# Sixteen extra keys multiplied with full rows, and two transform tables loaded by another engine

### Which function is being tuned?

```python
proj = jnp.einsum('bld,de->ble', u, w_in[i])           # 16 meta tokens + 1024 tokens
f_in, f_gate, q, k, v, a_gate = jnp.split(proj, SPLIT_POINTS, axis=-1)
# Fourier branch: fftn over tokens and channels, real part, mixed, gated
fr = jnp.real(jnp.fft.fftn(f, axes=(1, 3), norm='ortho'))
out = jnp.einsum('blgc,gcd->blgd', fr, w_fmix) + b_fmix
f_out = ... * jax.nn.silu(f_gate)
# attention branch: 8 query heads, 2 key heads, 64 channels, 1040 keys
s = jnp.einsum('bkgqd,bksd->bkgqs', q_blk, k) * (HEAD_DIM ** -0.5)
p = jax.nn.softmax(s, axis=-1)
return jnp.einsum('bkgqs,bksd->bkgqd', p, v)           # 1024 keys and the 16 meta keys
```

### Which lines change?

The last step of the value products reads all 128 rows of `VS1` and `PMT`, in which rows 32 to 127 are zero. GpSimd writes the zeros once, ahead of attention. `ct` and `st` move to other addresses over the low parts of x, and the sync engine asks for them when the last gate projection has read those parts. Other buffers (`pth`, `ptl`, `vs1`) move to make room.

```diff
--- before.py
+++ after.py
@@ -238,8 +238,8 @@
         WXL = [at(f"wxl{j}", [P, 1024], F32R, 174.75 + 4 * j) for j in range(2)]
 
 
-        CT = at("ct", [P, 6, NK], F32, 68.25)
-        ST = at("st", [P, 6, NK], F32, 74.5)
+        CT = at("ct", [P, 6, NK], F32, 59.5)
+        ST = at("st", [P, 6, NK], F32, 65.59375)
         F2 = [at(f"f2{a}", [P, 4, 4 * P + 2 * NREM], F32, 92 + 8.25 * a) for a in range(2)]
         FE = at("fe", [P, 4, NM + 1], F32, 137.5)
         FO = at("fo", [P, 4, NM + 1], F32, 146)
@@ -252,16 +252,16 @@
         PSB = at("psb", [P, NL], F32, 162.75)
 
 
-        PTH = [at(f"pth{j}", [P, 8, HALF], F32R, (27, 68.25)[j]) for j in range(2)]
-        PTL = [at(f"ptl{j}", [P, 8, HALF], F32R, (43, 84.25)[j]) for j in range(2)]
+        PTH = [at(f"pth{j}", [P, 8, HALF], F32R, (27, 59)[j]) for j in range(2)]
+        PTL = [at(f"ptl{j}", [P, 8, HALF], F32R, (43, 75)[j]) for j in range(2)]
         PM = [at(f"pm{j}", [P, 4, META], F32, 205.75 + 0.25 * j) for j in range(2)]
         KEYS = [at(f"keys{j}", [P, 2, 1056], F32R, 137.5 + 8.25 * j) for j in range(2)]
         KHH = [k[:, 0, 0:L] for k in KEYS]
         KLL = [k[:, 1, 0:L] for k in KEYS]
         PMR = at("pmr", [P, 4, P], F32R, 203.5)
         PMX = at("pmx", [P, 4, P], F32, 203.5)
-        PMT = at("pmt", [2 * META, HALF], F32R, 108.5)
-        VS1 = [at(f"vs1{j}", [P, 9, P], F32R, 59 + 4.625 * j) for j in range(2)]
+        PMT = at("pmt", [P, HALF], F32R, 108.5)
+        VS1 = [at(f"vs1{j}", [P, 9, P], F32R, 91 + 4.625 * j) for j in range(2)]
         QST = [at(f"qst{j}", [P, T], F32R, (199, 101.25)[j]) for j in range(2)]
         PB = [at(f"pb{j}", [P, T], F32, (154.75, 158.75, 112.75, 116.75)[j]) for j in range(4)]
         SMC = at("smc", [P, 2, 4 * META], F32, 203)
@@ -444,7 +444,7 @@
             return (vec if on_vector(s) else pooled).on(("split", s))
 
         def project(e, s, blocks, xh, xl, outs, name, hi=None, lo=None, m=P, used=True, between=None, total=None, n=0,
-                    low_last=False):
+                    low_last=False, read=()):
 
 
             high, low = weights_of(s)
@@ -466,6 +466,8 @@
                     t = e.matmul(o, lhsT=weights[:, blk * P:blk * P + m], rhs=xx(kt, c0, cn), start=n == 0,
                                  stop=n == total - 1, skip_group_check=True)
                 n += 1
+                if pas == 1 and kt in read:
+                    t.then_inc(*psum.up(("x low read", kt)))
             if n == total:
                 t.then_inc(*(psum.up(name, ("used", s)) if used else psum.up(name)))
 
@@ -881,7 +883,7 @@
                 e.wait_ge(*acted.on(("head in", 3 + m)))
             else:
                 e.wait_ge(*vec.on(("gate", m - 2)))
-            project(e, S_IN1 + 10 + m, full, xh, xl, halves(p), ("gate", m))
+            project(e, S_IN1 + 10 + m, full, xh, xl, halves(p), ("gate", m), read=(1, 2) if m == KT - 1 else ())
 
         def act_gate(e, m):
 
@@ -912,10 +914,11 @@
                              skip_group_check=True)
             t.then_inc(*psum.up("mixes"))
 
-        def act_fourier_loads(e):
-
-            e.wait_ge(*psum.on(("gate", KT - 1)))
+        def sync_fourier_loads(e):
+
+            e.wait_ge(*psum.on(("x low read", 1)))
             load(e, "ct", CT[:, :, :], dft[0].rearrange("(m p) n -> p m n", p=P))
+            e.wait_ge(*psum.on(("x low read", 2)))
             load(e, "st", ST[:, :, :], dft[1].rearrange("(m p) n -> p m n", p=P))
 
         def dve_fold(e):
@@ -1113,9 +1116,17 @@
                 e.transpose(PS[C][:, kt // 4, (kt % 4) * P:(kt % 4) * P + P], V1[:, kt * P:kt * P + P], SQC[:, 0, :])
             e.transpose(PS[Dp][0:2 * META, 0, 0:P], V1[:, T:L + META], SQC[:, 0, :]).then_inc(*psum.up("v turned"))
 
+        def pool_meta_zeros(e):
+
+            e.wait_ge(*psum.on(("mixed", MT5 - 1)))
+            for kv in range(2):
+                e.memset(VS1[kv][:, 8, :].bitcast(F32), 0.0)
+            e.memset(PMT[:, :].bitcast(F32), 0.0).then_inc(*pooled.up("meta zeros"))
+
         def act_values_in(e):
 
             e.wait_ge(*psum.on("v turned"))
+            e.wait_ge(*pooled.on("meta zeros"))
             for kv in range(2):
                 e.activation(VS1[kv][:, 0:8, 0:64], v_both[kv], ACT.Copy)
                 e.activation(VS1[kv][0:2 * META, 8, 0:64], v_meta[kv], ACT.Copy).then_inc(*acted.up(("v high", kv)))
@@ -1223,7 +1234,6 @@
             s = (g // 2) % 2
             for n in range(6 * third, min(6 * third + 6, 17)):
                 kt, hl = divmod(n, 2)
-                rows = slice(0, P) if kt < 8 else slice(0, 2 * META)
                 rh = (PTH, PTL)[hl][g % 2][:, kt, :] if kt < 8 else PMT[:, :]
                 if n == 0:
                     e.wait_ge(*vec.on(("p low", 4 * g + 3, 1)))
@@ -1231,7 +1241,7 @@
                         e.wait_ge(*acted.on(("out", g - 1)))
                 if n == 16:
                     e.wait_ge(*acted.on(("meta turned", g)))
-                t = e.matmul(PS[Dp][:, 1, :], lhsT=VS1[s][rows, kt, :], rhs=rh, start=n == 0, stop=n == 16,
+                t = e.matmul(PS[Dp][:, 1, :], lhsT=VS1[s][:, kt, :], rhs=rh, start=n == 0, stop=n == 16,
                              skip_group_check=True)
             if third == 2:
                 t.then_inc(*psum.up(("out", g)))
@@ -1306,7 +1316,7 @@
                     e.wait_ge(*psum.on(("meta turned", g)))
                     if g >= 1:
                         e.wait_ge(*psum.on(("out", g - 1)))
-                    e.activation(PMT[:, :], PS[Dp][meta_rows(g), 0, :], ACT.Copy).then_inc(*acted.up(("meta turned", g)))
+                    e.activation(PMT[0:2 * META, :], PS[Dp][meta_rows(g), 0, :], ACT.Copy).then_inc(*acted.up(("meta turned", g)))
                 if u >= 4 and u % 4 == 0 and u <= NU:
                     act_meta_exps(e, u // 4 - 1)
                 if g >= 0 and phase == 2:
@@ -1405,6 +1415,7 @@
                     dve_parts(e, u - LAG)
 
         def pool_attention(e):
+            pool_meta_zeros(e)
             e.wait_ge(*vec.on("v low"))
             for u in range(NU + AHEAD + 1):
                 v, g = u % 4, u // 4
@@ -2849,6 +2860,8 @@
                 if s == 4:
                     load(e, "cos1", COS1[:, :], rope1[0])
                     load(e, "sin1", SIN1[:, :], rope1[1])
+                if s == S_OUT1 + 2:
+                    sync_fourier_loads(e)
                 if s == S_OUT1 + 4:
                     sync_residual(e)
                 if S_OUT1 + 9 <= s < S_OUT1 + 13:
@@ -2906,7 +2919,6 @@
                 act_gate(e, m)
                 if m in (3, 4):
                     act_keys(e, m - 3)
-            act_fourier_loads(e)
             act_fourier(e)
             act_attention(e)
             act_out1(e)
```

### What did one profiled run look like?

How to read it: one execution, slowest core, us unless ns; L and a number is a source line. 1 busy time by engine, 2 the same in 40 slices (tenths; PEclk the granted TensorE clock), 3 DMA queues, 4 the chain that set the end, 5 groups by cost and what they waited for, 6 DMA issues and landing times.

```text
span 933.0 us, 12420 instructions; the slowest of 8 cores (926.0 to 933.0 us)
## 1 busy us (share of the span) xinstructions
PE 910.1 (98%) x4762; PEld 761.0 (82%) x4762; DVE 649.0 (70%) x907; ACT 484.1 (52%) x797; POOL 228.2 (24%) x180
## 2 busy tenths in 40 slices
PE   7999999999899999999989999999999999999998
PEld 6999888788787888888768887889888788887876
DVE  5514475744289999898967578756567545899996
ACT  6301214030238898888882343336227635787784
POOL 0304513433103655665440004003022200000000
PEclk8999999999999999999999999999999999999999
DMA  8501111011300000000015531021116419799991
GB/s 251 157 24 34 35 46 46 23 46 54 105 1 1 1 1 1 1 2 1 1 38 214 193 96 47 33 91 51 40 40 215 160 49 314 215 336 325 332 327 66
DMA packets 28714, 93.65 MB, mean 100 GB/s; under 512 B 3248, under 2 KB 6064, under 8 KB 28656
## 3 DMA queue, kind: packets, MB, share of 16 engines
q1 hardware_dynamic: 25440, 87.68, 29.2%
q10 hardware_dynamic: 3216, 5.18, 1.7%
HBM read 92.33 MB, written 0.52 MB: 100 GB/s over the span
## 4 chain that ended last, share of the span: by engine, by line
PE 85%; DVE 9%; ACT 3%; DMA 2%; issue 1%; SPq 0%; ACTq 0%; DVEq 0%
PE psb L466 12%; PE psa L466 12%; PE psb L1707 8%; PE psa L1707 7%; PE psd L1234 7%; PE psc L1202 6%; PE psa L1880 2%; PE psb L1880 2%; DVE ul L1688 2%; PE psd L1707 2%; PE psa L2194 2%; PE psa L1190 1%; PE psa L1189 1%; PE psb L1189 1%; PE psb L1190 1%
## 5 line engine op out<-in xcount | busy, mean ns | idle before, releaser
L1688 DVE TENSOR_TENSOR ul<-uraw,uh 128x1024 fp32r<-128x1024 f32 (+1 forms) x97 | 114.9, 1230 | 21.6 <-ACT uh L1682 21.4
L1682 ACT ACTIVATE uh<-uraw 128x1024 fp32r<-128x1024 f32 (+1 forms) x109 | 107.1, 1035 | 2.8 <-DMA uraw<-blocks 2.8
L1375 DVE TENSOR_TENSOR ptl<-psc,pth 128x512 fp32r<-128x512 f32 x128 | 82.1, 684 | 12.6 <-ACT pth L1278 12.4
L1278 ACT ACTIVATE pth<-psc 128x512 fp32r<-128x512 f32 x128 | 69.6, 595 | 23.3 <-PE psc L1202 23.2
L1688 POOL TENSOR_TENSOR ul<-uraw,uh 128x1024 fp32r<-128x1024 f32 (+1 forms) x12 | 31.2, 2605 | 195.7 <-ACT uh L1682 195.7
L483 POOL TENSOR_TENSOR wh<-wraw,one 128x1024 fp32r<-128x1024 f32 x16 | 31.9, 1991 | 164.5 <-PE psa L466 47.7
L1202 PE MATMUL psc<-sqc,pb 128*128 128x128 f32 x512 | 68.8, 277 | 2.4 <-DVE ptl L1375 1.1
L1202 PEld LDWEIGHTS psc<-sqc,pb 128*128 128x128 f32 x512 | 56.4, 141 | 10.6 <-issue 3.9
L1234 PE MATMUL psd<-pth,vs 128*128 128x512 f32 x128 | 51.7, 404 | 1.3 <-ACT ot L1330 1.2
L1234 PE MATMUL psd<-ptl,vs 128*128 128x512 f32 x128 | 50.5, 394 | 0.0
L486 POOL TENSOR_TENSOR wl<-wraw,wh 128x1024 fp32r<-128x1024 f32 x16 | 40.2, 2510 | 1.3
(11 more groups left out here) (680 smaller groups left out, 2512.8 us busy)
## 6 DMA issues: line engine op xcount, KB each, us to landing
uraw<-blocks SPq DMA_DIRECT2D x102, 512.0 KB, 15.2
wraw<-slabs SPq DMA_DIRECT2D x34, 512.0 KB, 3.7
x<-xT SPq DMA_DIRECT2D x8, 520.0 KB, 12.1
h<-xT SPq DMA_DIRECT2D x8, 512.0 KB, 8.5
uraw<-blocks SPq DMA_DIRECT2D x7, 384.0 KB, 3.1
rmask<-rmask ACTq DMA_DIRECT2D x4, 512.0 KB, 4.5
uraw<-blocks SPq DMA_DIRECT2D x4, 288.0 KB, 2.8
ct<-dft ACTq DMA_DIRECT2D x1, 780.0 KB, 6.0
```

The costliest lines, as they stand in the source:

```text
L1278: e.activation(PTH[g % 2][:, 4 * h:4 * h + 4, v * P:v * P + P], PS[C][:, h, :].rearrange("p (k q) -> p k q", q=P), ACT.Copy).then_inc(*act ...
L1375: e.tensor_tensor(PTL[g % 2][:, 4 * h:4 * h + 4, v * P:v * P + P], PS[C][:, h, :].rearrange("p (k q) -> p k q", q=P), PTH[g % 2][:, 4 * h: ...
L1682: e.activation(uh(u)[:, 0:w], URAW[raw_place(u)][:, 0:w], ACT.Copy).then_inc(*acted.up(("unit high", u)))
L1688: e.tensor_tensor(ul(u)[:, 0:w], URAW[raw_place(u)][:, 0:w], uh(u)[:, 0:w], SUB).then_inc(*done.up(("unit low", u)))
```

### What were the times without the change?

| what | measured |
|---|---|
| median time | 935.43 us |
| the profiled execution: its own time, its span | 934.76 us, 933.0 us (core 6) |
| spans of cores 0 to 7 | 932.9, 926.0, 926.0, 932.4, 926.5, 930.8, 933.0, 926.7 us |
| TensorE busy, core 6 | 910.1 us (98%) |
| VectorE, ScalarE, GpSimd busy | 649.0, 484.1, 228.2 us |
| chain that ended last | PE 85%, DVE 9%, ACT 3%, DMA 2% |
| TensorE's wait for `st`, cores 6, 0, 1, 5 | 3.0, 2.5, 1.0, 4.7 us |
| granted clock 249.9 to 255.0 us, core 6 | 0.67 |
| TensorE busy from 291 to 482 us, core 6 | 189.6 of 191 us, clock 1.00 |

### What did the forecast say?

TensorE, busy 98% of the span, was taken to set the end where the change acts; 935.4 - 4.8 (tables) - 4.5 (full rows) = 926.1 us, predicted as 926.2 us, range 923.8 to 929.2 us.

### Faster or slower?

Faster: a run takes 1.1% less time than it did.

The change takes the kernel from 935.47 us (median of 6 runs beside it) to 925.21 us. The ratio is 0.9888, with a 95% interval of 0.9874 to 0.9901. The medians on both sides contain one run disturbed by a lower clock on some cores (1048.5 and 1034.0 us); the ratio leaves these out.

What follows compares the result with a forecast made beforehand.

Steps and rivals of the forecast that it cites:

- Both mechanisms: Early table requests end TensorE's wait and slow products, 4.8 us; full rows in the 16 extra-key products save 4.5 us.
- The tables: At the first table products on the profiled core: 3.0 us of waiting plus 1.8 us of slow products removed, 4.8 us.
- The step that asking about 9 us earlier leaves no wait: Sync engine asks from about 228.5 and 230 us, 17 us before TensorE wants the tables; removes 3.01 us of standing still.
- The slow products after the wait: First two groups of six table products take 2.43 and 2.33 us against 1.48, at granted clock 0.67: 1.8 us.
- The full rows: Extra-key product in attention: 0.30 us too much, 16 times; all 128 rows taken to save 0.28 us each, 4.5 us.
- a likely miss: At the extra-key product: only part of the gain, because a semaphore wait keeps the first interval long; no size given.
- the weight load can run under the product ahead: At the extra-key product with all 128 rows: weight load overlaps the preceding product, saving 0.28 us each time.
- The feared loss: Full rows lower attention's granted clock from 1.00 to about 0.93, costing 14 us, near 940 us; slower by over 2%: 0.02.
- two of the cores that were slowest before, 6 and 0, to end close together: Core 0, at 932.9 us with 2.5 us of waiting and a like clock loss, would end close to core 6.

### Why was the prediction right?

The measured 925.2 us lies inside the forecast 923.8 to 929.2 us, 1.0 us under the point forecast of 926.2. Both mechanisms held; that the number came so near is in part luck, as the last paragraph of this section shows.

**Main cause.** The kernel fell from 935.47 to 925.21 us through two independent savings, each about half. (1) The two tables of the Fourier branch are asked for about 10 us earlier, so TensorE no longer waits for the second one (3.0 us on the core that was slowest before), nor runs slowly after that wait (1.8 us). (2) The product of the 16 extra keys' values no longer breaks TensorE's run of full-row products (0.33 us, 16 times). With the early table loads alone the kernel took 929.37 us (ratio 0.9932, interval 0.991 to 0.9953); with the full rows alone 930.15 us (0.9939, interval 0.9923 to 0.9955); with both 925.21 us (0.9888, interval 0.9874 to 0.9901). The product of the two single ratios, 0.9871, fits the whole within the intervals of the three. With the late load and the full rows the tables lay at their new addresses and the wait was back; with the early load and the 32-row product all buffers had moved and attention took 182.2 us again. So the moved buffers explain neither saving.

**The tables: forecast 4.8 us, measured 5.1 us on the core that was slowest before.** The forecast took 3.0 us of waiting and 1.8 us for products that ran slowly after it. Measured: the way from the first mixing product to the first table product shrank from 12.4 to 9.2 us, and that from there to the first extra-key product from 49.8 to 47.9 us. The step that asking about 9 us earlier leaves no wait held: the requests came 1.5 and 1.9 us after the start of the mixing before and come 8.6 and 7.2 us ahead of it now, 10.1 and 9.1 us earlier, and no core waits. With ScalarE asking at that early moment there was no wait either (923.45 us in one run); with ScalarE asking late there were waits up to 4.5 us, so the moment is the cause and not the engine or its queue.

**The slow products after the wait.** On the cores with a long wait the granted clock was 0.67 (between the levels of 1.2 and 2.4 GHz) in the 5 us after a wait of 3.0 us before the change, and 0.66 after one of 4.5 us with the late load; it is 1.00 in the same stretch after the change. Cores that waited 1.9 us or less kept a clock of 1.00. So a core with a long wait paid for it once more, by 1.8 us.

**The full rows: forecast 4.5 us, measured 5.3 us.** The mechanism was right, and the size a little low. The forecast saw the intervals of 0.32 and 0.44 us around the 32-row product against 0.23 us elsewhere, worked out 0.30 us, and then took 0.28 without a reason of its own; it had named a semaphore wait that keeps the first interval long as a likely miss. None was kept: the intervals became 0.24 and 0.23 us with the same waits in place, and 15 groups shrank from 182.2 to 177.2 us, 0.33 us each, 5.3 us for 16. The two intervals themselves give 0.29 us. The rest lies right behind them, where the forecast did not look: the eight products after the extra keys' one took 0.85 us from their start to the next product's before (300.09 to 300.94 us) and 0.79 us after (292.25 to 293.04 us). The forecast counted nearly all of this, as TensorE was busy 189.6 of 191 us there, and no other engine took any of it back.

**What exactly costs.** The forecast said that with full rows the weight load can run under the product ahead. It does: the load starts 0.2 us ahead of its product, where the 32-row load started with it. The runs sharpen this: 64 rows cost as much as 32 (182.3 us), 96 rows as little as 128 (177.3 us), and three 32-row products in a row add only 0.23 us each, with 0.33 us before the first and 0.43 us after the last. The cost belongs to the passage from full-row work to a product on 32 or 64 rows and back: 0.1 us on the way in and 0.2 us on the way out, with some 0.05 us more in the eight products behind it, over the 0.23 us of full-row products. It did not come with 96 rows. The Trainium skill, page TensorEngine Tiling (Array Packing), section Key Properties, says that changing the tiling mode drains TensorE. These runs agree in where the cost falls, and put the two passages together at 0.3 us; the draining itself no trace shows. The load itself is not the cost: the Trainium skill, page TensorE: Matmul & The Clock Gate, section LDWEIGHTS (loading the stationary operand), says that 32 rows load in the same time as 128, and here they took 0.18 and 0.19 us.

**The feared loss.** The forecast's way to slower, a lower granted clock in attention through the added rows, did not come: it stays 1.00 from 282 to 474 us.

**What was not foreseen: which core ends last.** The forecast expected two of the cores that were slowest before, 6 and 0, to end close together, and took the gain in the two changed stretches for the kernel's. Before, the four cores with waits of 2.5 us or more for the table were the four slow ones (930.8 to 933.0 us), and the others ended at 926.0 to 926.7 us. After, all cores pass from mixing to the last extra-key product in about 234.3 us, and the profile's slowest is core 1, which had waited only 1.0 us before. That core's last stage takes 455.1 us (468.6 to 923.7 us), where it was 451.2 us before; among other waits it now waits 3.0 us for VectorE's second-block sums, shown here in the list of TensorE's waits on core 1 after the change (us, times, longest). In all TensorE waits 10.1 us in that stage there, where it waited 5.5 us before:

```profile
PE psc L2598 <- DVE h L2592: 3.0, 2, 2.3
...
PE psa L2141 <- ACT mv L2151: 1.2, 1, 1.2
PE psc L2190 <- DVE uq L2421: 0.6, 1, 0.6
```

For the first of these lines the wait was 0.0 to 1.6 us on the cores before. Why that core waits longer in its last stage is left open. Nor is it always that core: over the seven executions of 923.9 to 925.8 us the last to end was core 1, 2, 4 or 5, at 922.1 to 923.9 us.

From the slowest core before (933.0 us) to the slowest after (923.7 us) the difference is 9.3 us. The changed stretches give 10.1 us of it and a start of the mixing that was 3.2 us earlier (237.5 and 234.3 us) gives more, but the last stage was 4.0 us longer (451.1 and 455.1 us). The forecast had neither of the last two, and they nearly cancel; that part of the agreement is luck.

### What carries over to other kernels?

A short contraction is not always cheap: one product on 32 of 128 rows in a run of full-row ones cost 0.33 us more than the same product padded with zeros. The padding itself cost nothing: full-row products and 32-row ones in a row both followed each other at 0.23 us. Pad to full rows where such a product stands alone, or put several in a row. A transfer should be asked for when its buffer comes free and not when the stage ends: 9 to 10 us earlier took away all waits for the tables here. A wait of TensorE is worth more than its own length when the granted clock falls after it, here 1.8 us more. With several cores read all of them: before the change the four with waits of 2.5 us or more ended last, but among them it was not the longest wait (4.7 us, 930.8 us) that set the time but one of 3.0 us on a core that had come to the stage later (933.0 us).

### What did the runs show of the hardware?

- 96 rows behave as 128, and 64 as 32: starts 0.24 and 0.23 us apart against 0.33 and 0.43 us.
- The same two table loads, asked for at the same point of the program by all 8 cores, kept TensorE waiting 0.5 to 4.7 us before the change, and 0.4 to 4.5 us with the late load and the full rows. Counted from each core's own start, the cores that asked for the first table by 235.9 us waited 1.0 us at most in both executions, and those that asked from 236.3 us on waited 1.9 to 4.7 us. Why the later ones wait longer is not shown. One core's wait says little of the others'.
- Writing the zeros once cost GpSimd 0.34 us for two blocks of 128x128 and 0.53 us for 128x512, off the path.
